# One layer of a hybrid decoder on eight cores: SSD steps and gates in another order

**Trace summary.** One profiled execution on the slowest core, in us unless ns is written; L12 is line 12 of the kernel. 1 busy time (PEld: TensorE's weight loads), 2 busy tenths in 40 slices (PEclk: granted clock), 3 DMA queues, 4 the chain that ended last, 5 costly groups with the idle time before them and its releaser, 6 DMA issues.

```text
span 2482.7 us, 44548 instructions; the slowest of 8 cores (2465.1 to 2482.7 us)
## 1 busy us (share of the span) xinstructions
PE 2280.9 (92%) x15857; PEld 1466.7 (59%) x15857; DVE 1367.0 (55%) x2725; ACT 890.7 (36%) x1632; POOL 674.0 (27%) x753
## 2 busy tenths in 40 slices
PE   4898999879998899877999999999999999999994
PEld 3477887548446565445667545555555676446773
DVE  3668434874335735884421496888888985000113
ACT  3665543652226534553121343333333332111110
POOL 0336522550003723541100130222221210110223
PEclk8999998999999999998999999999999999999997
DMA  8785788934986865846668999766655896997997
GB/s 195 151 168 107 129 160 130 121 101 136 192 157 134 193 140 98 127 120 205 153 123 173 173 193 178 165 154 158 162 145 132 184 177 123 178 152 130 174 202 153
DMA packets 83336, 381.52 MB, mean 154 GB/s; under 512 B 9904, under 2 KB 18352, under 8 KB 58032
## 3 DMA queue, kind: packets, MB, share of 16 engines
q0 software_dynamic: 43952, 283.27, 62.7%
q1 hardware_dynamic: 34560, 78.63, 11.2%
q10 hardware_dynamic: 4608, 16.78, 1.8%
HBM read 576.88 MB, written 59.85 MB: 256 GB/s over the span
## 4 chain that ended last, share of the span: by engine, by line
PE 71%; DVE 10%; issue 7%; ACT 5%; DMA 3%; POOL 1%; SPq 0%; DVEq 0%; POOLq 0%; ACTq 0%
PE psum L978 23%; PE psum L1001 12%; PE psum L922 10%; PE psum L491 7%; PE psum L860 5%; PE psum L623 5%; PE psum L683 2%; ACT L1112 1%; DMA t_xst<-xl 1%; DMA t_wslot<-w_down 1%; DVE t_caccb L1665 1%; DMA x_B<-t_mo 1%; DVE t_cacc L1673 1%; DVE t_mix L1895 1%; PE psum L1021 1%
## 5 line engine op out<-in xcount | busy, mean ns | idle before, releaser
L978 PE MATMUL psum<-t_h,t_wslot 128*128 128x324 bf16 (+2 forms) x4224 | 697.5, 326 | 3.6 <-DVE t_fa L2119 2.9
L978 PEld LDWEIGHTS psum<-t_h,t_wslot 128*128 128x128 bf16 x4224 | 410.3, 97 | 290.2 <-issue 7.0
L1001 PE MATMUL psum<-t_actT,t_wslot 128*128 128x321 bf16 (+1 forms) x1936 | 323.8, 329 | 5.8 <-DMA t_wslot<-w_down 4.1
L1506 ACT ACTIVATE t_fa<-psum,t_cpk 128x510 f32<-128x510 f32 (+2 forms) x264 | 175.9, 671 | 422.7 <-PE psum L978 313.0
L1001 PEld LDWEIGHTS psum<-t_actT,t_wslot 128*128 128x128 bf16 x1936 | 188.6, 98 | 141.4 <-issue 9.8
L922 PE MATMUL psum<-t_mix,t_wslot 128*128 128x321 bf16 (+1 forms) x1536 | 255.8, 329 | 5.0 <-ACT t_accw L1455 3.1
L922 PEld LDWEIGHTS psum<-t_mix,t_wslot 128*128 128x128 bf16 x1536 | 150.8, 98 | 108.5 <-issue 5.5
L2175 DVE TENSOR_TENSOR t_accf<-t_accf,t_sqf 128x510 f32<-128x510 f32 (+2 forms) x32 | 23.3, 730 | 322.4 <-ACT t_sqf L1534 322.4
L2108 DVE SCALAR_TENSOR_TENSOR t_fa<-psum,t_cpk,t_fa 128x510 f32<-128x510 f32 (+2 forms) x264 | 150.3, 569 | 76.9 <-ACT t_fa L1506 76.1
L2295 POOL TENSOR_TENSOR t_cacc<-t_cacc,t_caccb 128x512 f32<-128x512 f32 (+2 forms) x88 | 117.1, 1332 | 214.6 <-DVE t_caccb L1665 140.9
L2119 DVE SCALAR_TENSOR_TENSOR t_fa<-psum,t_cpk,t_fa 128x510 f32<-128x510 f32 (+2 forms) x264 | 150.4, 570 | 18.7 <-DVE t_fa L2108 0.5
(11 more groups left out here) (316 smaller groups left out, 3622.1 us busy)
## 6 DMA issues: line engine op xcount, KB each, us to landing
t_wslot<-w_up POOLq DMA_DIRECT2D x62, 1024.0 KB, 11.0
t_wslot<-w_in POOLq DMA_DIRECT2D x60, 1024.0 KB, 9.8
t_wslot<-w_down POOLq DMA_DIRECT2D x64, 704.0 KB, 8.9
t_wslot<-w_out POOLq DMA_DIRECT2D x32, 1024.0 KB, 11.2
t_wslot<-w_v POOLq DMA_DIRECT2D x16, 1024.0 KB, 9.9
t_wslot<-w_ub POOLq DMA_DIRECT2D x16, 1024.0 KB, 6.3
t_sj<-sstT POOLq DMA_DIRECT2D x32, 512.0 KB, 10.9
o_sst_s<-t_sj ACTq DMA_DIRECT2D x32, 512.0 KB, 6.7
```

The lines of the kernel that those rows point to most:

```text
L978: o = pe.matmul(bk[:, 0:n], W[:, kk * 128:(kk + 1) * 128], h[:, k, c0:c0 + n], start=(k == 0), stop=(k == 15))
L1001: o = pe.matmul(bk[ck][:, 0:n], W[:, k * 128:(k + 1) * 128], actT[g][:, kk, c0:c0 + n], start=(kk == 0), stop=(kk == 43))
L1506: a.activation(fa[q][z][:, o0:o0 + w], pb("fconv", g, c, z, ck)[:, 2:2 + w], AF.Identity, bias=fcw[:, ch, 3:4], scale=fcw[:, ch, 2:3]).the ...
```

**Timings so far.**

| | before |
|---|---|
| time, median of 3 | 2484.11 us (2481.86 to 2485.22) |
| profiled execution | 2484.28 us; span of the slowest core 2482.7 us |
| spans of the 8 cores | 2465.1 to 2482.7 us |
| TensorE busy | 2280.9 us (92%) |
| VectorE, ScalarE, GpSimd busy | 1367.0, 890.7, 674.0 us |
| chain that ended last | TensorE 71%, VectorE 10%, issue 7%, ScalarE 5%, DMA 3% |

**Computes.**

```python
h = rms_norm(x, norm_mix_pre)
proj = h @ w_in                      # [gMLP u | gMLP v | SSD z | SSD x,B,C | SSD dt]
u = gelu(a_u); v = layer_norm(gelu(a_v))           # gate: 16 heads of 128
s = einsum("hts,bnshd->bnthd", tril(w_s), v) + b_s # per chunk of 128 tokens
gate_out = u * s
xbc = silu(causal_depthwise_conv(xbc, state, w, b))  # 4 taps
y, new_state = ssd_scan(x, dt, a, B, C, state)     # 32 heads of 64, chunks of 128
y = (y + d_skip * x) * silu(z)
y = y * rsqrt(mean(y * y over 512 columns) + EPS) * norm_w
x = x + rms_norm([gate_out || y] @ w_out)
f = (gelu(g) * u) @ w_down           # g, u: conv of rms_norm(x) @ w_up, 3 taps
x = x + rms_norm(f)
```

**Patch.**

- Stage x: where a unit has sample tokens, ScalarE copies them from PSUM into SBUF, and VectorE's sample taps read SBUF; the PSUM banks are released after the last tap on prompt columns (`read`), not after the last sample tap (`tap`). Transposed x tiles in the light stages alternate between banks 5 and 6.
- SSD: the mean of step s-3 stands ahead of the diagonal sums of step s-1; it was the mean of s-2 at the end of the step. VectorE folds and writes the output before it reads the off-diagonal product. GpSimd's decayed products wait for VectorE's output of step s-3 (or its decay masks), not for xdt.
- Tails: three u blocks (head 0, both chunks; head 1, first chunk), with their gelus, stand in the last steps of each SSD. Statistics, masked spatial weights and the first loads are also done there.
- Gate: three gelu buffers instead of two; spatial products and state products follow by a schedule. Half A's table Q and masked weights are stored in DRAM and loaded by half B, which no longer makes row sums or Q. The normalisation of v lies on VectorE.
- Sample means: four means go into four quarters of a bank with one root for all, after two W_out units instead of four.

```diff
     def pe_xunit(pe, g, u, half, W):
         c = ORD[g][u]
         runs = XCH[g][0]
-        r0 = pe_pair(pe, runs[0][1], len(runs) == 2, de, "tap", g, c)
+        if XCH[g][3] and u >= 2:
+            pe.wait_ge(aq.h, aq.of("tap0", g, ORD[g][u - 2]))
+        r0 = pe_pair(pe, runs[0][1], len(runs) == 2, de, "read", g, c)
...
+    def T_bank(u):
+        return 5 if u % 2 and 5 <= u <= 17 else 6
+
     def pe_lite_T(pe, g, u):
         c = ORD[g][u]
         pe.wait_ge(aq.h, aq.of("silu", g, c))
-        if u >= 1:
+        if u == 5:
+            pe.wait_ge(aq.h, aq.of("etot", g))
+        elif 6 <= u <= 18:
+            pe.wait_ge(de.h, de.of("evT", g, ORD[g][u - 2]))
...
+        def ahead(h, ck):
+            if ck == 0 and h == 0:
+                gate_w[g] = pe_w(pe)
+                if g == "A":
+                    pe.wait_ge(de.h, de.of("xdt", g, 15))
+            elif (h, ck) == (0, 1):
+                if g == "A":
+                    pe.wait_ge(ae.h, ae.of("E", g, 30))
+                else:
+                    pe.wait_ge(aq.h, aq.of("ln", "rst", g, 15))
+            elif g == "B":
+                pe.wait_ge(de.h, de.of("xdt", g, 19))
+            pe_gu(pe, g, h, ck, gate_w[g])
...
-        for s in range(nstep + 2):
+        for s in range(nstep + 1):
             i, q = s // 4, s % 4
             vt = min(i, 3) if s < 16 else None
             if s < nstep:
@@ -797,49 +831,92 @@
                         Wb = pe_w(pe)
                     tile_prep(i)
                 front(s)
-            if 1 <= s <= nstep:
+            if s >= 3:
+                mean(s - 3)
+            if g == "B" and s == nstep:
+                ahead(1, 0)
+            if s:
                 diagonal(s - 1)
             if vt is not None:
                 pe_vunit(pe, g, vt, q, Wa, Wb)
-            if 1 <= s <= nstep:
+            if s:
                 state(s - 1)
-            if s >= 2:
-                mean(s - 2)
             if vt is not None and q == 3:
                 pe_vunit(pe, g, vt, 4, Wa, Wb)
                 pe_wdone(2)
+            if g == "B" and s == 17:
+                ahead(0, 0)
+            if g == "B" and s == 18:
+                pe_RpS(pe, 0)
+                pe_RpS(pe, 1)
+            if g == "B" and s == 19:
+                ahead(0, 1)
+        if g == "A":
+            mean(14)
+            ahead(0, 0)
+            ahead(0, 1)
+            ahead(1, 0)
+            mean(15)
...
+    def pe_gu(pe, g, h, ck, W):
+
+        n = 2 * h + ck
+        if g == "A":
+            b = (n + 2) % 4
+        else:
+            b = n % 3 if n < 6 else (0, 7, 1, 2)[(n - 6) % 4]
+        if g == "B" and n == 7:
+            pe.wait_ge(ae.h, ae.of("EpS", 3))
+        ring["n"] += (b - ring["n"]) % 8
+        bk = pe_bank(pe, 8, ae, "gu", g, h, ck)
+        c0, n, o0 = ZCH[g][ck]
+        for k in range(16):
+            kk = (h % 2) * 16 + k
+            o = pe.matmul(bk[:, 0:n], W[:, kk * 128:(kk + 1) * 128], H[g][:, k, c0:c0 + n], start=(k == 0), stop=(k == 15))
+        o.then_inc(mm.h, mm.ev("gu", g, h, ck))
...
+    GATE_SP = {"A": {h: [h - 2] for h in range(2, 10)}, "B": {h: [h - 3] for h in range(3, 11)}}
+    GATE_SP["A"].update({10: [8, 9], 11: [10], 12: [11], 13: [12], 14: [13], 15: [14]})
+    GATE_SP["B"].update({11: [8], 12: [9, 10], 13: [11], 14: [12, 13], 15: [14]})
+    GATE_YO = {2: [0], 3: [1], 4: [2], 5: [3], 6: [4], 7: [5], 8: [6, 7], 9: [8], 10: [9], 11: [10], 12: [11], 13: [12],
+               14: [13, 14], 15: [15]}
...
     def pe_sample_mean(pe):
 
         t = GT["B"]
+        pe.wait_ge(ae.h, ae.of("gu", "B", 15, 1))
         for q in range(4):
             pe.wait_ge(aq.h, aq.of("sq", "B", 16 + q))
-            if q:
-                pe.wait_ge(aq.h, aq.of("ln", "rst", "B", 15 + q))
             for b in range(4):
-                o = pe.matmul(ps[:, 7, 0:128], c512[:, :], t["EpS"][:, q, b * 128:(b + 1) * 128],
+                o = pe.matmul(ps[:, 7, q * 128:(q + 1) * 128], c512[:, :], t["EpS"][:, q, b * 128:(b + 1) * 128],
                               start=(b == 0), stop=(b == 3))
-            o.then_inc(sx.h, sx.ev("mean", "B", 16 + q))
+        o.then_inc(sx.h, sx.ev("mean", "B", 19))
...
+            ring["n"] += -ring["n"] % 4
             j0 = wcur[0]
             W = []
             for f in range(4):
+                if f == 3:
+                    pe.wait_ge(de.h, de.of("yoj", 15))
                 W.append(pe_w(pe))
                 unit(f, 0, W[f])
-            pe_sample_mean(pe)
+                if f == 1:
+                    pe_sample_mean(pe)
             pe.wait_ge(dq.h, dq.of("yout", g, 19))
             for f in range(4):
...
-            a.copy(h[:, :, 3:11], x3)
+            a.copy(hist_s[:, c, :], psf[:, r + npr - 3:r + npr])
+            a.copy(h[:, :, 3:11], x3).then_inc(aq.h, aq.ev("tap0", g, c))
             a.copy(h[:, :, 0:3], hs).then_inc(aq.h, aq.ev())
-            a.copy(hist_s[:, c, :], psf[:, r + npr - 3:r + npr])
             a.wait_ge(aq.h, aq.n)
-            o = a.copy(hs, x3[:, :, 5:8])
+            a.copy(hs, h[:, :, 8:11]).then_inc(aq.h, aq.ev("hist", g, c))
+            return
...
+        def offdiag(s):
+            i, q = s // 4, s % 4
             if i < 4:
                 ep = m["Ep%d" % (s % 2)]
                 v.wait_ge(sx.h, sx.of("yo", g, s))
@@ -1901,25 +2017,55 @@
             i, q = s // 4, s % 4
             if s < nstep:
                 front(s)
-            if 2 <= s < 18:
+            if 2 <= s < 18 and (g, s) != ("A", 17):
                 fold(s - 2)
             if g == "A" and s == 1:
                 dve_halo_out(v)
-            if 3 <= s < 19:
+            if 3 <= s < 19 and (g, s) != ("A", 17):
                 out(s - 3)
+            if s < nstep:
+                offdiag(s)
+            if (g, s) == ("B", 20):
+                dve_wsTs(v, 0)
             if 1 <= s <= nstep:
                 diagonal(s - 1)
             if 1 <= s <= nstep:
                 state(s - 1)
-            if 4 <= s < 19 and q < 3:
+            if 4 <= s < 16 and q < 3:
                 for k in (2 * q, 2 * q + 1) if q < 2 else (4,):
                     stats(i - 1, k)
+            if (g, s) == ("A", 16):
+                out(14)
+                dve_wsTp(v)
+            if (g, s) in (("A", 16), ("B", 20)):
+                for k in range(5):
+                    stats(3, k)
+                if g == "A":
+                    fold(15)
+                v.wait_ge(dq.h, dq.of("gs", g, 3, 4))
+                for k in range(5):
+                    v.bn_aggr(gst[:, k, 0:2], gs[:, k, :, :].rearrange("p a b -> p (a b)")).then_inc(dq.h, dq.ev("gvar", g))
...
-            pl.wait_ge(de.h, de.of("xdt", g, s))
+            if 3 <= s < 19:
+                pl.wait_ge(dq.h, dq.of("yout", g, s - 3))
+            else:
+                pl.wait_ge(dq.h, dq.of("Lh", g, 2 * s + 1))
...
+            a.wait_ge(sx.h, sx.of("mean", g, 19))
+            ln_exp(a)
+            r = t["EpS"][:, :, 0:128]
+            a.activation(r, ps[:, 7, :].rearrange("p (q t) -> p q t", t=128), AF.Ln, bias=4 * EPS).then_inc(aq.h, aq.ev())
+            a.wait_ge(aq.h, aq.n)
+            a.activation(r, r, AF.Exp, scale=-0.5).then_inc(aq.h, aq.ev("rst", g, 19))
...
+        s.wait_ge(de.h, de.of("Q", 15))
+        s.dma_start(out=qb_d[:, :], in_=GT["A"]["Q"][:, :, :].rearrange("p a b -> p (a b)")).then_inc(tab_out.h, tab_out.dma("all"))
+        s.dma_start(out=wsb_d[:, :], in_=GT["A"]["wsTp"][:, :, :].rearrange("p a b -> p (a b)")
+                    ).then_inc(tab_out.h, tab_out.dma("all"))
...
+        s.dma_start(out=t["wsTp"][:, :, :].rearrange("p a b -> p (a b)"), in_=wsb_d[:, :]).then_inc(ws_in[0].h, ws_in[0].dma("B"))
+        s.wait_ge(de.h, de.of("D", "B", 17))
+        s.dma_start(out=t["Q"][:, :, :].rearrange("p a b -> p (a b)"), in_=qb_d[:, :]).then_inc(q_in.h, q_in.dma("B"))
```

More of the change, by code:

```diff
@@ L380, in pe_wdone @@
             wfree[j] = mm.n
-    ring = {"n": 0, "free": {}}
+    ring = {"n": 2, "free": {}}
     psf = ps[:, :, :].rearrange("p a b -> p (a b)")
@@ new lines, in pe_RpS @@
+    def pe_RpS(pe, q):
+        if q == 0:
+            pe.wait_ge(de.h, de.of("Stadd", "B", 15))
+        elif q == 1:
+            pe.wait_ge(de.h, de.of("yo", "B", 15))
+        else:
+            pe.wait_ge(ae.h, ae.of("EpS", q - 2))
+        for b in range(4):
+            h = 8 * q + 2 * b
+            o = pe.matmul(ps[:, 6 + q % 2, b * 128:(b + 1) * 128], selp["B"][:, h // 2, :], csT[:, 4, :])
+        o.then_inc(sx.h, sx.ev("RpS", q))
+    GATE_SP = {"A": {h: [h - 2] for h in range(2, 10)}, "B": {h: [h - 3] for h in range(3, 11)}}
@@ L817, in pe_gate @@
[L817 to L829, removed]
+        if g == "A":
+            pe.wait_ge(de.h, de.of("D", g, 15))
+            pe.wait_ge(de.h, de.of("Stadd", g, 15))
+            pe.wait_ge(aq.h, aq.of("ln", "rst", g, 15))
+            pe.wait_ge(dq.h, dq.of("wslp", 1))
@@ L919, in unit @@
                 k = (i + 16) % 32
```

(88 more changed lines are left out.)

217 lines of the change are left out of this document (105 added, 112 removed).

**After the run.** The kernel now needs 1.5% less time.

The changed kernel takes 2442.56 us (median; 2438.84 to 2454.7), the kernel before, on the same chip, 2483.51 us: a ratio of 0.9848, 95% interval 0.983 to 0.9866. That is 41 us faster. The profiled execution took 2440.09 us.

The account below looks back on a forecast made before the run. The prediction took TensorE to bound the kernel, with gains where it stops: A's tail and gate 11, B's 16, sample means 7, x of B 12, SSD 6, together 52 us, from 2484 to 2432 us, range 2412 to 2452.

Parts of the forecast that it names:

- Tails and gates: SSD tails and gate heads: u blocks fill A's idle TensorE, 11 us; B drops the Q rebuild and fetches state early, 16 us.
- the GpSimd order counts as nothing: SSD: the changed order of GpSimd's products was booked with no gain, as was the second transpose bank.
- VectorE's busy time as a floor: SSD: VectorE, busy 120.27 of 154.00 us, limits the gain to 6 us of 19.2 over both halves.
- the mean's wait as a cost of its place: SSD: the mean's wait for the sum costs 19.2 us over both halves and vanishes behind the next step's sums.
- part of the wait would turn up at the next link: SSD: most of the 19.2 us saved turns into waits on the next link, leaving 6 us.
- The strongest way to a slower kernel: SSD: held-back GpSimd products delay state sums in each of 32 prompt steps by some 2 us; 2496 us, slower chance 0.02.
- x of B: Stage x of half B: banks freed after the prompt taps let TensorE run almost without a stop; 12 us of 14.3.
- Sample means: Ahead of W_out of B: four dependent mean and root rounds become one, covered by two W_out units; 7 us.

**Why the prediction was right, and which of its steps were wrong.**

The forecast was 2432 us in a range of 2412 to 2452; the kernel took 2442.56 us. The direction and most places of the gain were right. Three steps failed, all about the SSD, and the other terms were off in size. That the time lies inside the range is partly luck: the changed kernel with only GpSimd's old wait put back has a ratio of 0.9877 (0.9861 to 0.9894) to the kernel before, which is 2453 us on this scale, at the edge of the range. An effect that the forecast counted as nothing made up for terms that it took too high.

- **Tails and gates: the largest term, right in kind, too high.** A tail is the end of an SSD stage, where TensorE has no v block left to compute. The forecast took 11 us for A's tail and gate and 16 us for B's, from idle TensorE and its lower clock. They gave 5.6 and 12.6 us. With the three u blocks put behind the tails A took 85.7 us instead of 78.2 and B 120.1 instead of 111.7, and the kernel 0.64% longer. So the u blocks in the tails, whose removal costs 15.9 us by stage lengths where the whole gain is 45.6, are the main cause of the measured gain. By whole kernels they are not to be told from GpSimd's order, the next cause: the ratios are 0.9890 (0.987 to 0.991) with the blocks late and 0.9877 (0.9861 to 0.9894) with GpSimd's old wait.
- **Why A gave half of its 11 us.** The three blocks are 5.5 us of matmuls, and behind them TensorE still waits 5.3 us for the last mean (6.8 us before). Over A's tail and gate on core 1, idle time went from 15.0 to 11.4 us and matmul time from 69.0 to 66.8. In B idle time went from 22.9 to 14.3 us and matmul time from 103.5 to 98.9. (The forecast's stretches of B begin 6.6 us after the last v block, so its 19.8 us of idle time leave out 3.1.) The granted clock of B's tail went from 0.78 to 1.00, full speed, which is the upper of its two levels of 1.2 and 2.4 GHz, and was 0.93 with the blocks late. In A it went from 0.72 to 0.89 over 541 to 560 us and was 0.87 with the blocks late. Of B's 12.6 us, 4.2 stay with the blocks late; the reused table, the third gelu buffer and the new schedule of the gate weren't tried by themselves.
- **Step that failed: "the GpSimd order counts as nothing".** It is the second cause. Holding GpSimd's products back until VectorE had written its output, with nothing else changed in the kernel before, made the kernel faster (ratio 0.9957, 0.9937 to 0.9978) and took the SSD of B from 148.0 to 138.8 us, of the 136.6 us reached. VectorE's bf16 product of decay mask and C·B took 1342 ns on average before and 524 ns with GpSimd held back. With GpSimd's old wait put back in the changed kernel it took 1405 ns, and the SSD of B 143.6 us.
- **The page that bears on it.** The Trainium skill, "SBUF — State Buffer", section "Who interferes with whom", says that a VectorE instruction with two SBUF inputs contends with a GpSimd instruction that reads SBUF, and that one with at most one SBUF input outside the two-port modes does not. The traces agree: the product with two SBUF inputs went from 1342 to 524 ns. The operation whose second tensor is in PSUM took 342 ns before, where none of its 60 instructions had a GpSimd product beside it, and 342 ns in the changed kernel, where all 60 had one. GpSimd's own product stayed at 1050 ns (1056 after).
- **Step that failed: VectorE's busy time as a floor.** The forecast let VectorE's 120.27 of 154.00 us limit what the SSD could gain, 6 us over both halves. The busy time held contention: for the same 222 instructions it fell from 115.22 to 95.61 us, and B alone gained 11.4 us.
- **Step that failed: the mean's wait as a cost of its place.** TensorE waited 12.5 us in B's SSD for the sum that the mean reads. With the mean put back to its old place in the changed kernel the SSD of B took 135.7 us, no more than with it moved, and TensorE did not wait for the sum. With only GpSimd held back in the kernel before, the wait was 1.5 us. The move pays in B's tail and gate, 111.7 us instead of 118.0, of which 4.9 us are a wait for roots. That part of the wait would turn up at the next link was right: TensorE's wait for the state sum grew from 3.4 to 6.7 us in B's SSD.
- **The strongest way to a slower kernel did not occur.** GpSimd did wait before its products, 4.66 us in the step that was looked at (1010 to 1015 us), while TensorE computed a v block, and in the kernel before the same wait made the SSD of B 9.2 us shorter, not longer.
- **The gain of A's SSD went into transfers.** In A's SSD TensorE no longer waits for the mean's sum (6.7 us before on core 1), but it waits 6.9 us for two weight blocks of v (2.3 to 7.7 us on the other cores), and its clock falls to 0.89 behind that. A's stage stayed at 150.2 us, 149.0 before. Without the copies of u's weights in the same queue it took 143.9 us. The DMA engines were busy for 1.00 of the time from 426 to 500 us in the kernel before as well, so this could have been read ahead of the run; the forecast hadn't asked what the faster steps would run into.
- **x of B: right in kind, 12 us forecast, 5.6 measured** for x and z. Freeing the banks earlier gives 2.7 us of it (198.3 us without, 195.6 with). TensorE still waits 8.8 us for the prompt taps, 14.3 us before. In the chain of the changed kernel the steps there go through GpSimd's sum of A's squares and ScalarE's taps, so the release met the next link. That this link is the limit is read from the chain, and not tested.
- **Sample means: 7 us forecast, 10.6 measured** for the whole of W_out of B. From the first mean to the next W_out product it took 11.7 us before and 3.6 after, so 8.1 us lie at the means themselves, near the forecast. No wait stands around the four means now. The first stretch of W_out, 34.80 us, has 34.79 us of matmuls. This part was read from the traces and not put back by itself.
- **Sum.** Tails and gates -18.2 us of 27, W_out -10.6 of 7, x and z -5.6 of 12, SSD -10.2 (11.4 less 1.2) of 6: 44.6 us against 52. With x and z of A it is 45.6, and 41 by the medians, as the FFN was 3.2 us and the start 0.8 us longer in the trace of the changed kernel.

**What to carry to other kernels.**

Busy time of VectorE is not a fixed cost: compare the mean of one instruction with the same instruction where GpSimd is idle. If it is longer, try to delay GpSimd until VectorE's whole run over SBUF operands is done; here a wait on the first part of the run only moved the overlap (ratio 0.9999, 0.9986 to 1.0012), and one on the whole run paid (0.9957). Independent matmuls put into a stage's tail fill idle time, and can raise the clock as well (1.00 against 0.93 in B, hardly in A). They do so only where they stand ahead of the longest wait and are as long as it: in A 5.3 us of it were left. Before a gain is booked for two like stages, look at the DMA share of each: here A's, at 1.00 for 74 us in the kernel before, kept its length, and B's, at 0.62, became shorter.

**What the runs showed of the hardware that was not expected.**

- VectorE's 128x512 bf16 product of two SBUF operands takes 0.42 us where no GpSimd product runs beside it. On average it took 1342 ns in the SSD of B before, while GpSimd's products keep their time (1050 ns before, 1056 after). With GpSimd's product moved onto them, VectorE's output of 128x128 (bf16 from fp32 operands in SBUF) rose from 340 to 535 ns on average, and the fp32 fold of 128x256 from 408 to 961 ns.
- Two blocks of 1 MB in GpSimd's queue landed 37.6 us after their issue where the queue also held copies from DRAM to DRAM, and 13.0 us after it where the copies were left out. The Trainium skill, "DMA: Bandwidth & Descriptors", section "Two DMAs through the same engine are not ordered", says that within one queue of an engine descriptors start in order. The late landing behind the copies fits that, but with the engines busy for 0.99 of the time it would fit without it too; no run here tells the two apart.
